# A two-layer decoder trunk: the inverse root of the norms by logarithm and exponential on ScalarE

### Which function is being tuned?

```python
def rms_norm(x, g):
    x32 = x.astype(F32)
    y = x32 * lax.rsqrt(jnp.mean(x32 * x32, axis=-1, keepdims=True) + RMS_EPS)
    return (y * g.astype(F32)).astype(x.dtype)

def layer_forward(x, c, pos, lw, conv_buf, h0, attn_fn):
    ...
    f = swiglu(rms_norm(x, g[0]) * (1 + sc1) + sh1, w_gu[0], w_dn[0])
    x = x + 0.5 * gt1 * rms_norm(f, g[1])
    h = rms_norm(x, g[2]) * (1 + sc2) + sh2
    xl, gl, q, k, v, qi, ki, wi = project(h, w_in_l, pos)
    ...
    x = x + gt2 * rms_norm(y, g[3])
    f = swiglu(rms_norm(x, g[4]) * (1 + sc3) + sh3, w_gu[1], w_dn[1])
    x = x + 0.5 * gt3 * rms_norm(f, g[5])
    return x, (k, v, ki, hT, new_buf)
```

### Which lines change?

ScalarE takes the logarithm of the mean square plus the small constant, waits for it on a new semaphore `log_done`, and takes the exponential of -0.5 times it, in place. `root_ready` is raised behind the exponential. VectorE's reciprocal of `rinv` is gone from both places. Line numbers are those of the file.

```diff
@@ -321,6 +321,7 @@
         sq_ready = sig("sq_ready", 3 * DC)
+        log_done = sig("log_done", 6)
         root_ready = sig("root_ready", 6)
@@ -881,7 +882,9 @@
             def root(l, k):
 
                 sc.wait_ge(ss_ready.sem, ss_ready.at(l, k + 1))
-                act_fn(tok2(rinv[:, :]), halves(3), ACT.Sqrt, bias=eps[:, 0:1], scale=1.0 / D).then_inc(root_ready.sem, 1)
+                act_fn(tok2(rinv[:, :]), halves(3), ACT.Ln, bias=eps[:, 0:1], scale=1.0 / D).then_inc(log_done.sem, 1)
+                sc.wait_ge(log_done.sem, log_done.at(l, k + 1))
+                act_fn(rinv[:, :], rinv[:, :], ACT.Exp, scale=-0.5).then_inc(root_ready.sem, 1)
@@ -1157,7 +1160,6 @@
                     dve.wait_ge(root_ready.sem, root_ready.at(l, r + 1))
-                    st.link(v.reciprocal(rinv[:, :], rinv[:, :]))
                     for c in range(DC):
```

### Where does the old version spend its time?

How to read it: one execution, slowest core, us unless ns; L and a number is a source line. 1 busy time by engine, 2 the same in 40 slices (tenths; PEclk the granted TensorE clock), 3 DMA queues, 4 the chain that set the end, 5 groups by cost and what they waited for, 6 DMA issues and landing times.

```text
span 3033.0 us, 51281 instructions
## 1 busy us (share of the span) xinstructions
PE 2535.3 (84%) x19882; PEld 2313.5 (76%) x19882; DVE 1224.9 (40%) x2184; ACT 739.3 (24%) x1102; POOL 278.6 (9%) x521
## 2 busy tenths in 40 slices
PE   5999998875487779999969999969464857899997
PEld 4999998763155769999969999969342547899997
DVE  3333323554473263332253332254355623533323
ACT  2222222321222232222232221232122222322221
POOL 0000000332221000000000000013322210000000
PEclk8999999987555889999989999989775558999998
DMA  5444332221211223333314444322221211232221
GB/s 207 152 153 154 132 123 77 86 88 46 73 51 48 70 77 119 125 118 99 91 70 147 150 150 137 102 72 93 66 60 54 68 45 56 89 108 97 81 84 61
DMA packets 123737, 293.91 MB, mean 97 GB/s; under 512 B 20161, under 2 KB 53474, under 8 KB 123266
## 3 DMA queue, kind: packets, MB, share of 16 engines
q1 hardware_dynamic: 106288, 261.75, 25.8%
q0 software_dynamic: 16512, 25.35, 2.9%
q10 hardware_dynamic: 722, 3.77, 0.3%
HBM read 287.01 MB, written 3.77 MB: 96 GB/s over the span
## 4 chain that ended last, share of the span: by engine, by line
PE 69%; issue 9%; DVE 8%; POOLq 5%; SPq 3%; POOL 3%; DMA 1%; ACT 1%; DVEq 0%; ACTq 0%
PE ps L537 20%; PE ps L539 19%; PE ps L538 19%; POOLq L414 3%; PE ps L552 3%; POOL sb_down L417 2%; PE ps L745 2%; PE ps L723 2%; SPq L414 2%; SPq L417 1%; POOLq L417 1%; PE ps L503 1%; PE ps L560 1%; DMA sb_wslot<-w_ada 1%; PE ps L734 1%
## 5 line engine op out<-in xcount | busy, mean ns | idle before, releaser
L538 PE MATMUL ps<-sb_h_lo,sb_w_hi 128*128 128x272 f32 x3360 | 974.4, 290 | 0.0
L537 PE MATMUL ps<-sb_h_hi,sb_w_hi 128*128 128x272 f32 x2816 | 830.3, 295 | 48.3 <-DVE sb_h_lo L1175 48.3
L539 PE MATMUL ps<-sb_h_hi,sb_w_lo_ffn 128*128 128x272 f32 x2816 | 817.7, 290 | 0.0
L899 ACT ACTIVATE sb_w_hi<-sb_wslot 128x1024 fp32r<-128x1024 f32 (+1 forms) x322 | 332.7, 1036 | 1503.5 <-PE ps L539 1487.1
L1149 DVE TENSOR_TENSOR sb_w_lo_ffn<-sb_wslot,sb_w_hi 128x1024 fp32r<-128x1024 f32 (+1 forms) x272 | 324.1, 1194 | 823.3 <-ACT sb_w_hi L899 823.3
L538 PEld LDWEIGHTS ps<-sb_h_lo,sb_w_hi 128*128 128x128 f32 x3360 | 640.7, 191 | 0.6
L537 PEld LDWEIGHTS ps<-sb_h_hi,sb_w_hi 128*128 128x128 f32 x2816 | 532.8, 189 | 72.9 <-issue 72.9
L539 PEld LDWEIGHTS ps<-sb_h_hi,sb_w_lo_ffn 128*128 128x128 f32 x2816 | 532.7, 189 | 0.0
L537 PE MATMUL ps<-sb_act_hi,sb_w_hi 128*128 128x272 f32 x1408 | 410.9, 292 | 14.3 <-DVE sb_w_lo_ffn L1149 14.3
L538 PE MATMUL ps<-sb_act_lo,sb_w_hi 128*128 128x272 f32 x1408 | 408.1, 290 | 0.0
L539 PE MATMUL ps<-sb_act_hi,sb_w_lo_ffn 128*128 128x272 f32 x1408 | 407.9, 290 | 0.0
(11 more groups left out here) (238 smaller groups left out, 2806.1 us busy)
## 6 DMA issues: line engine op xcount, KB each, us to landing
sb_wslot<-ffn_w_gu SPq DMA_DIRECT2D x176, 512.0 KB, 3.6
sb_wslot<-w_ada SPq DMA_DIRECT2D x144, 512.0 KB, 4.5
sb_wslot<-ffn_w_down SPq DMA_DIRECT2D x64, 512.0 KB, 3.6
sb_wslot<-w_in SPq DMA_DIRECT2D x34, 512.0 KB, 3.5
sb_wslot<-ffn_w_down SPq DMA_DIRECT2D x32, 384.0 KB, 3.1
sb_down<-kidx_cache POOLq DMA_DIRECT2D x256, 32.0 KB, 2.0
sb_wslot<-w_out SPq DMA_DIRECT2D x16, 512.0 KB, 3.5
sb_down<-k_cache SPq DMA_DIRECT2D x128, 64.0 KB, 1.8
```

The source lines that it names most:

```text
L537: mm(out, wh, xh, start=(kc == 0), stop=False)
L538: mm(out, wh, xl, start=False, stop=False)
L539: last = mm(out, wl, xh, start=False, stop=(kc == of - 1))
L899: act_fn(w_hi[n % 2][:, 0:rows, :], wslot[slot][:, 0:rows, :], ACT.Copy).then_inc(w_hi_done, 1)
```

### How fast was the old version?

| | before |
|---|---|
| median of 3 runs | 3034.89 us (3033.73 to 3037.38) |
| profiled execution | 3034.7 us, span 3033.0 us |
| TensorE busy | 2535.3 us (84%) |
| VectorE busy | 1224.9 us (40%) |
| ScalarE busy | 739.3 us (24%) |
| chain that ended last | TensorE 69%, VectorE 8%, ScalarE 1% |

### Did it help?

Change in run time: -0.39%.

The changed kernel takes 3022.95 us (median of 6 runs, 3021.57 to 3027.53), the kernel before 3035.71 us (median of 6, 3033.73 to 3037.38). The ratio is 0.9961, with a 95% interval of 0.9948 to 0.9974: 12.8 us less, where 19 were forecast, and outside the stated range. The profiled execution took 3021.57 us, its span is 3019.6 us.

What follows compares the result with a forecast made beforehand. TensorE carries most of the chain, except at twelve norms, where the serial root stage bounds it. Reciprocals 43.1 us out, exponentials 8.5 in, table loads 15.7 in: 3034.9 - 34.6 + 15.7 = 3016 us, range 2998 to 3020.

Steps and rivals of the forecast that it cites:

- What one norm is worth: Root stage of each norm: a 3.55 us reciprocal and 0.04 us step go; 0.65 exponential, 0.06 semaphore step, likely 1.31 load come.
- The sum: Whole kernel: 3034.9 us, minus 34.6 for reciprocals replaced by exponentials, plus 15.7 for table loads, gives 3016 us.
- The tables: ScalarE at each root: logarithm's set lacks the exponential, one exposed load between them, 12 x 1.31 = 15.7 us; two in three.
- In all twelve norms: At the twelve norms the engines work serially, so whatever shortens the root stage shortens the whole time at every norm.
- The rival that the prediction named: At each root both loads, 2.62 us, exposed plus 0.4 us drain each: 3036 us; within 0.2% 0.03, slower 0.02.

### Why was the prediction wrong: a third of the norms lay in the shadow of a fetch?

The prediction was 3016 us with a range of 2998 to 3020; the measured time is 3022.95 us, a gain of 12.8 us in place of 19. The main cause is that the saving at four of the twelve norms only lengthened TensorE's wait for a series of transfers: with these four norms alone shortened, by 11.6 us in all, the kernel before didn't get faster (ratio 0.9998, interval 0.9988 to 1.0007).

**What one norm is worth: right.** The sum took away a reciprocal of 3.55 us and its step, and added an exponential of 0.65 us, a semaphore step and a table load of 1.31 us: 1.57 us net. Measured from the start of the root to VectorE's first product, it is 4.33 us before and 2.71 after, 1.62 us. The exponential took 0.656 us, and ran 0.02 us behind its table load.

**The tables: right.** The kernel before loads one table for a square at its start and another for the square root soon after, though the square root's table serves squares too; from that the prediction held, at two in three, that the logarithm would get a set without the exponential. The changed kernel has twelve table loads of 1.28 us between logarithm and exponential, and twelve ahead of the logarithm, which end before TensorE's sums come. With Identity in place of the logarithm all 24 are gone, and the kernel takes 3007.8 us: 15.2 us less. Eight exposed loads would be 10.3 us and twelve 15.4; the measurement, uncertain by some 5 us, doesn't decide between them. The Trainium skill ("ScalarE activation tables: per-element evaluation and per-set limits", section "Table sets in the compiler and the runtime") has the back end place loads by the greedy longest run. By that, the square root's set would have been loaded at the start of the kernel before, as it serves the squares too; the trace shows another load for the square root at 41.11 us, with squares and copies alone between the two, so the rule does not hold there. The Trainium skill ("ScalarE: Activation LUTs", section "What ACT_TABLE_LOAD costs") adds a drain of about 1380 ns to the load's 1283 ns. The load's 1283 ns is what the trace has; from the logarithm's end to the exponential's start it is 1.3 us in all, so no such drain shows here.

**"In all twelve norms": wrong, and this is the step that failed.** The prediction took each norm's saving as a saving of the whole, because the steps from one norm to the next products are serial. Only about eight of the twelve norms count. The six norms of a layer are counted from 0. In each layer the norm behind the first feed-forward block and the one ahead of the projection (norms 1 and 2) run while GpSimd issues the cached index keys one page at a time. That series starts at the end of the feed-forward block, ahead of norm 1 (first issue 514.10 us, root of norm 1 at 514.23), and the last product with its keys comes 184 us later, whatever happens between: 183.9 us before, 184.3 after. TensorE waited 83.7 us in both layers together for these keys already; it now waits 88.9. Of the 6.5 us that norms 1 and 2 give in the two layers, TensorE gives 5.2 back in that wait.

Three runs show it. With norms 1 and 2 alone shortened, by 2.9 us each and so 11.6 us in all, the kernel takes 3033.4 us, a ratio of 0.9998 (0.9988 to 1.0007) to the kernel before, and TensorE waits 9.3 us longer for the keys. With the keys fetched in a quarter of the issues, the same edit brings 2941.4 us down to 2929.6 (8.5 us by the ratios, uncertain by some 5). And the change at the other eight norms alone gives 3022.86 us, within the noise the whole of its gain. The row that carried this was in the profile of the kernel before: `PE ps L659 <- DMA sb_down<-kidx_cache: 83.7, 6, 23.8`, the second largest of the waits of TensorE's matmuls. It says that a stretch of the kernel ends with a transfer, and a saving ahead of such a wait counts only if the series of transfers starts behind the saving, and so moves with it.

**The sum put right.** Eight norms at 1.62 us are 13.0 us, and 12.8 were measured (7.9 to 15.8 by the interval). The two traces, cut at the starts of the roots, come to the same sum: the four stretches that begin at norms 0 and 4 are 8.3 us shorter together, the three from norm 3 to 4 and from norm 5 to the next layer 3.1 us, and the tail 1.6 us, 13.0 in all. The stretches from norm 1 to norm 3 are 1.6 us longer in layer 0 and 0.8 shorter in layer 1, and the first loads came 1.4 us earlier in this execution. That the parts add up to 13.0 again is partly luck, as one execution of a stretch differs from another by as much as a norm is worth. From the root of norm 0 to the root of norm 1 in layer 0 the profiled execution of the kernel before took 467.28 us. In three other profiled kernels the code of this stretch is the same (the kernel before with norms 1 and 2 shortened, with the coarse fetch, and with both), and it took 469.3 in each.

**A second loss, behind norm 2.** Even with the coarse fetch, the norm ahead of the projection gives nothing. The stretch from its root to the root of norm 3 took 474.70 us in layer 0 of the kernel before with the coarse fetch and 474.52 with this norm 2.9 us shorter, and in layer 1 474.77 and 474.79. Part of it is TensorE's clock, a term that the prediction put at nothing: after the shorter pause TensorE runs longer at the lower level. In the first 4.5 us of the projection in layer 0 it made 25 matmuls at a granted clock of 0.67 in the kernel before, and 20 at 0.50 in the changed one. The 25th product starts 5.3 us behind the first one, where it was 4.4, so 0.9 of the norm's 1.6 us are lost there.

Two smaller terms, which the forecast did not have, work against each other within this. The exponential's table is also that of the tanh in the feed-forward block, so four loads there are gone; in the first block VectorE's product behind the tanh comes 18.2 us behind the norm's first product, where it was 18.6 (and 19.6 to 19.8 in the three other profiles with the same code there). And TensorE, which falls to 1.2 GHz in the pauses of the norms, makes the next sums of squares partly at that level, with matmuls of 0.66 us there and 0.39 at the high one. The stretches from norm 3 to 4 gave 2.0 us in layer 0 and 0.7 in layer 1, and the one from 5 to 0 gave 0.5, where 1.6 were taken out.

**What stays open.** With the coarse fetch the change is worth 13.9 us, and not the 19.4 that twelve norms would give. The norm ahead of the projection, 3.2 us in both layers, is part of the difference. One loss behind it is seen: the gate products behind the projection took 3.96 us twice in the changed kernel, at a granted clock of 0.62, where they took 2.07 and 3.43 in the kernel before with the same fetch, at 0.82, and 1.9 us of the lead were gone. That the clock explains all of the rest was not tested, and the two times are uncertain by some 5 us between them.

**The rival that the prediction named** (both loads of each norm exposed, and a further 0.4 us that no row showed, 3036 us) didn't occur: ScalarE was idle for at least 0.7 us behind each of the twelve loads ahead of the logarithm, waiting for TensorE's sums.

### What carries over to other kernels?

Before a saving per stage is multiplied by the number of stages, look at what the next join of the path waits for: if a serial stream of transfers on another queue begins ahead of the stage and ends behind it, the saving turns into a longer wait there, here 9.3 of 11.6 us. The test in the trace is the distance from the first issue of the stream to the last instruction that needs it, which stayed at 184 us. Two such norms that shrink by the same time can be worth different amounts, so look at what follows each. And for two functions of ScalarE in a row, count a table load between them unless the loads of the kernel before already show that one set holds both.

### What did the runs show of the hardware?

The same eight matmuls of the gates (128x272, f32) took 2.07 us at the high level of the clock and 3.96 at the low one, in the same kernel and 5 us apart. Which stretches meet the low level differs from execution to execution of the same code: in the 6 us from the first product of the first feed-forward block on, the granted clock was 0.72 in the kernel before (36 matmuls, from 63.70 us) and 0.53 in the one with norms 1 and 2 shortened (27 matmuls, from 62.07 us), which has the same code up to there. The stretch between the roots of norms 0 and 1 was 2.0 us shorter in the first.

Index keys fetched in 32 issues of four pages, in place of 128 issues of one page with the same bytes, make the kernel before 3.1% faster (2941.4 us against 3034.7 beside it, interval of the ratio 0.9674 to 0.9700), with other pages than the table names. In layer 0 the single pages are issued 1.35 us apart in the median (1.28 to 2.58), and each issue takes 0.54 us of it; the four-page transfers are mostly 0.94 us apart. The coarse form also leaves out the reading of each page's number from the table, so how much is due to the number of issues, and how much to that reading, was not told apart.
